# FFN output product: seven products of halves for 16 of a group's 22 chunks

**Profiler page.** How to read it: one execution, slowest core, us unless ns; L and a number is a source line. 1 busy time by engine, 2 the same in 40 slices (tenths; PEclk the granted TensorE clock), 3 DMA queues, 4 the chain that set the end, 5 groups by cost and what they waited for, 6 DMA issues and landing times.

```text
span 4959.8 us, 66879 instructions; the slowest of 8 cores (4944.2 to 4959.8 us)
## 1 busy us (share of the span) xinstructions
PE 4757.3 (96%) x24932; PEld 2463.3 (50%) x24932; DVE 2593.3 (52%) x3435; ACT 1107.1 (22%) x1837; POOL 443.0 (9%) x420
## 2 busy tenths in 40 slices
PE   5999999999989999999989999999999899999996
PEld 3886887564434444444434444444444344444443
DVE  6541553288974653255266415526888546514534
ACT  3320332221121221022232102221211222202211
POOL 0001000001001000100000010010000000011000
PEclk9999999999999999999999999999999999999998
DMA  8669877947629977976998997689565596688675
GB/s 154 73 75 179 126 86 120 197 58 85 81 36 178 180 90 102 187 93 81 239 164 141 174 193 96 81 161 170 65 81 64 86 232 94 84 162 137 89 140 120
DMA packets 795434, 614.28 MB, mean 124 GB/s; under 512 B 13936, under 2 KB 736880, under 8 KB 795120
## 3 DMA queue, kind: packets, MB, share of 16 engines
q0 software_dynamic: 729600, 370.17, 62.6%
q1 hardware_dynamic: 65520, 239.83, 14.6%
HBM read 885.20 MB, written 94.90 MB: 198 GB/s over the span
## 4 chain that ended last, share of the span: by engine, by line
PE 93%; DMA 3%; DVE 2%; issue 1%; ACT 1%; DVEq 0%; ACTq 0%; POOLq 0%
PE bank L349 49%; PE bank L414 39%; PE bank L364 3%; DMA ring<-ffn_w_in 2%; DMA ring<-ffn_w_out 1%; PE bank L532 1%; PE bank L513 1%; DVE H L1093 0%; DVE BIG L1072 0%; DVE BIG L1086 0%; PE bank L379 0%; DVE ACC L1373 0%; DVE BIG L1111 0%; DVE ACC L1022 0%; DVE H L1399 0%
## 5 line engine op out<-in xcount | busy, mean ns | idle before, releaser
L349 PE MATMUL bank<-BIG,ring 128*128 128x512 bf16 (+1 forms) x8384 | 1683.5, 363 | 18.9 <-DMA ring<-ffn_w_out 6.9
L349 PEld LDWEIGHTS bank<-BIG,ring 128*128 128x128 bf16 x8384 | 822.0, 98 | 874.6 <-issue 33.5
L349 PE MATMUL bank<-H,ring 128*128 128x512 bf16 (+1 forms) x4352 | 873.2, 363 | 21.2 <-DVE BIG L1256 10.2
L1187 DVE SCALAR_TENSOR_TENSOR SG<-bank,SG 128x512 f32<-128x512 f32 (+1 forms) x336 | 198.9, 638 | 1035.1 <-PE bank L349 961.6
L768 ACT ACTIVATE BIG<-bank 128x512 f32<-128x512 f32 (+1 forms) x600 | 309.0, 515 | 1595.5 <-PE bank L414 1285.8
L349 PEld LDWEIGHTS bank<-H,ring 128*128 128x128 bf16 x4352 | 427.5, 98 | 463.0 <-issue 23.9
L414 PE MATMUL bank<-H,BIG 128*128 128x512 bf16 (+1 forms) x3200 | 602.8, 342 | 34.6 <-ACT BIG L768 23.6
L414 PE MATMUL bank<-H,ring 128*128 128x512 bf16 (+1 forms) x3200 | 591.1, 338 | 7.5 <-ACT bank L806 7.5
L414 PE MATMUL bank<-BIG,ring 128*128 128x512 bf16 (+1 forms) x3200 | 591.1, 338 | 0.0
L1227 DVE SCALAR_TENSOR_TENSOR BIG<-BIG,CST 128x1024 f32<-128x1024 f32 x480 | 578.5, 1277 | 0.0
L1161 DVE TENSOR_TENSOR bank<-bank,BIG 128x512 f32<-128x512 f32 (+1 forms) x200 | 119.2, 596 | 690.4 <-ACT BIG L768 690.4
(11 more groups left out here) (94 smaller groups left out, 2208.6 us busy)
## 6 DMA issues: line engine op xcount, KB each, us to landing
ring<-ffn_w_in POOLq DMA_DIRECT2D x176, 1024.0 KB, 11.7
ring<-ffn_w_out POOLq DMA_DIRECT2D x64, 1024.0 KB, 14.7
SG<-x SPq DMA_DIRECT2D x120, 512.0 KB, 7.9
x<-SG SPq DMA_DIRECT2D x116, 512.0 KB, 8.0
ring<-w_in POOLq DMA_DIRECT2D x56, 1024.0 KB, 11.4
ring<-ffn_w_out POOLq DMA_DIRECT2D x64, 384.0 KB, 13.5
BIG<-x SPq DMA_DIRECT2D x40, 512.0 KB, 16.0
SG<-xT SPq DMA_DIRECT2D x34, 512.0 KB, 9.0
```

The source lines that it names most:

```text
L349: ins = e.matmul(banks[d][:, 0:hi - lo], w[:, kc, m * 128:(m + 1) * 128], rhs(k)[:, lo:hi], start=(k == 0), stop=(k == nkc - 1))
L1187: e.scalar_tensor_tensor(out=x[:, a:z], in0=banks[d][:, 0:z - a], scalar=scale, in1=x[:, a:z], op0=ALU.mult, op1=ALU.add).then_inc(*B.put( ...
```

**Timings so far.**

| what | value |
|---|---|
| time, median of 3 runs | 4962.71 us (4960.49 to 5284.04) |
| profiled execution's own time | 4961.22 us |
| its span, slowest core | 4959.8 us (other cores from 4944.2) |
| TensorE (PE) busy | 4757.3 us, 96% |
| VectorE (DVE) busy | 2593.3 us, 52% |
| ScalarE (ACT) busy | 1107.1 us, 22% |
| granted TensorE clock, mean | 0.983 to 0.986 of full speed |
| moved by DMA queues | 614.28 MB, 124 GB/s |

**Reference program.**

```python
def swiglu_ffn(h, w_in, w_out):          # D_MODEL 2048, D_FF 5632
    gate, up = jnp.split(h @ w_in, 2, axis=-1)
    return (jax.nn.silu(gate) * up) @ w_out

x = x + 0.5 * swiglu_ffn(rmsnorm(x, ffn1_norm), ffn1_w_in, ffn1_w_out)
x = x + mixer_block(rmsnorm(x, mix_norm), ...)
x = x + 0.5 * swiglu_ffn(rmsnorm(x, ffn2_norm), ffn2_w_in, ffn2_w_out)
return rmsnorm(x, final_norm)
```

**Patch.** In each of the eight output stages, block 0 of 8 stays as it was. In blocks 1 to 7, chunks 0 to 15 of the 22 go through seven products of halves, with the same four roles of banks; chunks 16 to 21 are added plainly to the same banks (`more`). The sums of activations S1, S3 and S4 go to buffers that are idle in that stage: TMP, RS and ACC2 (laid next to each other now) in group 0, E1 to E3 in group 1. S7 and S6 are written in place. The snapshots of B and D are scaled by -0.5 and added to `x`; the four quarters of the result are added by VectorE. As E1 to E3 lie where the next tile's input was loaded during the last output stage, 11 of these loads are issued after the stage.

```diff
@@ tensor: ffn_out
-            for cb in range(8):
-                product(((f, "y", g), cb), 2 * GB, lambda k: ACTB[:, k, :], pieces, ready if cb == 0 else None)
+            product((y, 0), 2 * GB, lambda k: ACTB[:, k, :], pieces, ready)
+            base = B.nxt
+            held = {}
+
+            def more(key, r, m, h, name):
+                cb, q = key[1:]
+                terms(key, r, held[cb, 6][1][:, 0:2 * GB - 16, m * 128:(m + 1) * 128],
+                      lambda k: ACTB[:, 16 + k, hv.cols(h, q)], hv.n, False, True, name)
+
+            def tail(key):
+                cb, q = key[1:]
+                more(key, "X", 0, 0, "11")
+                more(key, "Y", 1, 1, "22")
+                if q == hv.nq - 1:
+                    s_prod.put(("slot", held[cb, 6][0]), 0)
+
+            prev = None
+            for s, (cb, q) in enumerate(hv.out_steps()):
...
+                if q == 0:
+                    held[cb, 16] = slot()
+                n, w = held[cb, 16]
+                if s == 0:
+                    e.wait_ge(*s_op[y, "S4"])
+                free_role(key, "D")
+                terms(key, "D", w[:, 8:16, 128:256], lambda k: S4[:, k, hv.own(q)], hv.n, True, False, 4)
+                if s == 0:
+                    e.wait_ge(*s_op[y, "S3"])
+                free_role(key, "B")
+                terms(key, "B", w[:, 0:8, 0:128], lambda k: S3[:, k, hv.own(q)], hv.n, True, False, 3)
+                if prev is not None:
+                    tail(prev)
+                e.wait_ge(*B.read((key, "B"), "m3"))
+                e.wait_ge(*s_ws[y, cb, "c"])
+                terms(key, "B", WS[p][0], lambda k: ACTB[:, 8 + k, hv.cols(1, q)], hv.n, False, False, 5)
+                e.wait_ge(*B.read((key, "D"), "x"))
+                e.wait_ge(*s_ws[y, cb, "b"])
+                terms(key, "D", WS[p][1], lambda k: ACTB[:, k, hv.cols(0, q)], hv.n, False, False, 2)
+                e.wait_ge(*s_ws[y, cb, "a"])
...
+                terms(key, "X", WS[p][2], lambda k: S1[:, k, hv.own(q)], hv.n, False, False, 1)
+                if q == 0:
+                    held[cb, 6] = slot()
+                e.wait_ge(*B.read((key, "B"), "c12"))
+                more(key, "B", 0, 1, "12")
+                e.wait_ge(*B.read((key, "D"), "c21"))
+                more(key, "D", 1, 0, "21")
+                e.wait_ge(*B.read((key, "X"), "y"))
+                e.wait_ge(*s_ws[y, cb, "e"])
...
+                terms(key, "X", w[:, 8:16, 0:128], lambda k: ACTB[:, 8 + k, hv.cols(0, q)], hv.n, False, False, 7)
+                e.wait_ge(*s_ws[y, cb, "d"])
...
+                terms(key, "Y", w[:, 0:8, 128:256], lambda k: ACTB[:, k, hv.cols(1, q)], hv.n, False, False, 6)
+                if q == hv.nq - 1:
+                    s_prod.put(("slot", n), 0)
+                prev = key
+            tail(prev)
@@ vector: ffn_out
+            for s, (cb, q) in enumerate(steps):
+                key = (y, cb, q)
+                share(key, hv)
+                if prev is not None:
+                    finish(prev)
...
+                if cb < 7:
+                    weight_sums((y, cb + 1), "cbaed" if hv.nq == 1 else ("cba", "ed")[q])
+                if acc is not None and q == 0:
+                    acc.flush()
+                    if cb > 1 and side is not None:
+                        side(cb - 2)
+                for m in range(2):
+                    x, h = home(2 * cb + m)
+                    c = hv.cols(m, q)
+                    e.wait_ge(*s_ld[h][y, 2 * cb + m])
+                    e.wait_ge(*B.read((key, "BD"[m]), ("c12", "c21")[m]))
+                    e.tensor_tensor(out=x[:, c], in0=SN[1 + m][:, hv.own(q)], in1=x[:, c], op=ALU.add).then_inc(
+                        *s_less.put((key, m)))
+                quarter(key, "B", 0, 1, "12")
+                quarter(key, "D", 1, 0, "21")
+                prev = key
@@ scalar: ffn_out
+            for cb, q in hv.out_steps():
+                key = (y, cb, q)
+                e.wait_ge(*s_prod[key, 3])
+                snap(hv, key, "B", "m3", 0)
+                e.wait_ge(*s_prod[key, 5])
+                if prev is not None:
+                    e.wait_ge(*s_less[prev, 1])
+                snap(hv, key, "B", "c12", 1, -0.5)
+                e.wait_ge(*s_prod[key, 2])
+                snap(hv, key, "D", "c21", 2, -0.5)
+                e.wait_ge(*s_prod[key, 1])
+                x_to_y(hv, key)
@@ sync
-                e.wait_ge(*s_act[f, NB - 1])
-                for j in range(1, 12):
-                    load_input(t + 1, home_n, j, ((t + 1, 1), "n"))
```

More of the change, by code:

```diff
@@ L147, in emit_program @@
     ONES = sb("ONES", [128, 128], F32)
-    TMP = [sb(f"TMP{i}", [128, WCOL], F32) for i in range(4)]
-    RS = sb("RS", [128, WCOL], F32)
+    TMPS = sb("TMP", [128, 4, WCOL], F32)
+    TMP = [TMPS[:, i, :] for i in range(4)]
+    RSA = sb("RS", [128, 2, WCOL], F32)
+    RS, ACC2 = RSA[:, 0, :], RSA[:, 1, :]
     ACC = sb("ACC", [128, WCOL], F32)
-    ACC2 = sb("ACC2", [128, WCOL], F32)
     GH = sb("GH", [128, 8, HALO], F32)
@@ L222, in added @@
     def added(key, j, i):
+        if len(key) == 3 and j >= 2:
+            return B.read(((key, j // 2, Halves(key[0]).nq - 1), "XY"[j % 2]), "c")
         return B.read(((key, j // 2), j % 2, i))
@@ L250, in steps, with out_steps @@
                     for q in range(self.nq)]
+        def out_steps(self):
+            return [(cb, q) for cb in range(1, 8) for q in range(self.nq)]
     def roles(key, p, base):
@@ L296, in emit_program @@
                 for cb in range(8):
-                    w_blocks(f"ffn{half}_w_out", 2 * GB, cb * 256, 2 * GB * g)
+                    w_blocks(f"ffn{half}_w_out", 2 * GB, cb * 256, 2 * GB * g, (((tile, half), "y", g), cb))
             if half == 2:
@@ L403, in ffn_plain, with terms, free_role @@
                     after0()
+        def terms(key, r, wt, rhs, n, start, stop, name):
+            d, _ = B.at[key, r]
+            nk = wt.shape[1]
+            for k in range(nk):
+                ins = e.matmul(banks[d][:, 0:n], wt[:, k, :], rhs(k), start=(start and k == 0),
+                               stop=(stop and k == nk - 1), skip_group_check=True)
+            ins.then_inc(*s_prod.put((key, name)))
+        def free_role(key, r):
+            if B.before((key, r)) is not None:
+                e.wait_ge(*B.before((key, r)))
         def ffn_seven(f, g):
@@ L409, in ffn_seven @@
             held = {}
[L411 to L416, removed]
             def tail(key):
@@ L442, in ffn_seven @@
                     e.wait_ge(*s_op[f, "S4"])
[L443 to L445 removed]
+                free_role(key, "D")
+                terms(key, "D", w[:, 8:16, 128:256], lambda k: E3[:, k, hv.own(q)], hv.n, True, False, 4)
                 if first:
                     e.wait_ge(*s_op[f, "S3"])
[L448 to L450 removed]
+                free_role(key, "B")
+                terms(key, "B", w[:, 0:8, 0:128], lambda k: E2[:, k, hv.own(q)], hv.n, True, False, 3)
                 if prev is not None:
@@ L456, in ffn_seven @@
                     e.wait_ge(*s_copied[f, "B22"])
-                seven(key, "B", WS[p][0], lambda k: H[:, 8 + k, hv.cols(1, q)], False, True, 5)
+                terms(key, "B", WS[p][0], lambda k: H[:, 8 + k, hv.cols(1, q)], hv.n, False, True, 5)
                 e.wait_ge(*B.read((key, "D"), "x"))
@@ L474, in mixer @@
+            tail(prev)
+            s_prod.put(((y, 7), 1), 0)
+            B.nxt = (base + 4 * (len(hv.out_steps()) % 2)) % NBANK
         def mixer(t, pieces, mid):
@@ L633, in sync @@
                 e.wait_ge(*s_prod[(((0, 2), "y", 1), 7), 1])
-                load_input(t, home_n, 0, (f, "n"))
+                for j in range(12):
+                    load_input(t, home_n, j, (f, "n"))
                 e.wait_ge(*s_sq[(0, 2), 15])
@@ L761, in ffn_in, with snap, x_to_y @@
             e.copy(out=H[:, 0:8, hv.whole(0)], in_=XN[:, 0:8, hv.whole(0)]).then_inc(*s_copied.put((f, "B11")))
+        def snap(hv, key, r, part, sn, scale=1.0):
+            d, _ = B.at[key, r]
+            e.activation(out=SN[sn][:, hv.own(key[-1])], in_=banks[d][:, 0:hv.n], func=AF.Copy,
+                         scale=scale).then_inc(*B.put((key, r), part))
+        def x_to_y(hv, key):
+            if B.before((key, "Y")) is not None:
+                e.wait_ge(*B.before((key, "Y")))
+            dx, dy = B.at[key, "X"][0], B.at[key, "Y"][0]
+            e.activation(out=banks[dy][:, 0:hv.n], in_=banks[dx][:, 0:hv.n], func=AF.Copy).then_inc(
+                *B.put((key, "X"), "y"))
         def ffn_seven(f, g):
             hv = Halves(f)
[L766 to L769, removed]
             def gate(key, m, h, r=None):
@@ L811, in y_of, with finished, out_stage, ffn_out @@
             return (key, "y") if key[0] == "x" else (key, "y", 1)
-        def out_stage(key, home, pieces, gain, hkey, lo=HALO, side=None):
-            for cb in range(8):
[L815 to L822, removed]
```

(143 more changed lines are left out.)

47 lines of the change are left out of this document (26 added, 21 removed).

**After the run.** New time over old: 1.0084, so slower.

| | before | changed |
|---|---|---|
| time, median of 5 runs | 4964.47 us | 5014.45 us |
| profiled span, slowest core | 4959.8 us | 5012.9 us |
| ratio | 1 | 1.0084, 95% interval 1.0062 to 1.0107 |
| TensorE busy | 4757.3 us | 4696.7 us |
| VectorE busy | 2593.3 us | 2972.7 us |

The changed kernel is slower by 0.8%, though TensorE is busy for 60.6 us less. Times and ratios of the experiments are of runs in which neither die of four cores had a lower granted clock than the other; of the first and third experiment there was one such run each and of the fifth two, so these have no interval, and in the first and third the stages and spans are read from the cores of the die that was not slowed.

What follows compares the result with a forecast made beforehand. TensorE was taken to bound the kernel; 96 - 20 - 55 - 16 gave 5 us net gain, taken as 11 us because a less loaded DMA may land sooner: 4952 us, range 4905 to 5005 us.

Steps and rivals of the forecast that it cites:

- The saving: Blocks with seven products: 73 us saved in six stages of 512 columns, 24 us in the first half's two.
- 2 us had been allowed: Starts and ends of the eight output stages: 2 us lost each, 16 us in all.
- The main cause: Output stages: a chain through VectorE and the weight ring, costing 20 us with 512 columns and 55 us in the first half.
- the loss of this half: First tile's first half: the loop spans one block, 22 to 25 us instead of 18.0 in some ten blocks; 55 us lost.
- 13 + 2 + 2 us and 5 us of products after: First half's one-block loop: its summands, with 5 us of products last, for about 22 to 25 us per block.
- a less loaded DMA may land sooner: Weight loads: possible earlier landing, the reason for taking 11 us net gain instead of the summed 5 us.
- hide behind two plain blocks: Change of tiles: the next tile's later input loads hide behind two plain blocks of 55 us.
- the 20 us for all stages of 512 columns: Six stages of 512 columns: nothing to 2 us lost per block to the chain, 20 us in all.
- The loop over two blocks: Stages of 512 columns: load about 15 us plus 17 to 22 us, against 34.6 us.
- 96 us gained: All eight output stages: total saving on TensorE from fewer or cheaper products, 96 us.
- 91 us lost: Output stages: losses of 20 us with 512 columns, 55 us in the first half, 16 us at starts and ends.
- The strongest rival to the forecast: Output stages: loads land in 20 us beside the stores, every block waits, kernel 5010 us; no separate chance given.

Runs made afterwards that it cites:

- the first: Changed kernel, with the next block's weight sums moved behind the evictions only in the first half of the first tile: 4933.29 us.
- third experiment: Changed kernel, with the plain output product back in the two output stages of the first tile's first half: 4941.38 us.
- the fifth: Changed kernel, with the plain output product back only in the last output stage of the first tile: 5001.46 and 5009.63 us.

**Why the prediction was wrong.**

**The forecast.** It said 4952 us, 11 us faster, within 4905 to 5005; measured were 5014.45 us, slower by 0.8% (1.0062 to 1.0107). The sign, the size and the range were missed.

**The saving was right where nothing waits.** Matmuls of 512 columns were taken at 216 ns, so 8 of 88 less should save 1.7 us a block, 12.1 us a stage. The three output stages without an accumulator gained 11.0, 10.8 and 11.0 us, with the input product behind them, and 560 of the new matmuls ran in 121.04 us. About 1 us a stage goes at the start, where the first snapshot is waited for; 2 us had been allowed.

**The main cause was named, and sized too small.** The measured outcome comes from the two output stages of the first tile's first half: 197 us each instead of 157.5. With the input product between them, which took 2.6 us more, that is +82 us, more than the whole net loss of 53 us; the other six stages, with what lies around them, gained 28 us together. The mechanism is the one forecast. The slot of the weight ring that holds a block's 16 chunks comes free at the end of a block, the load for the block after next starts there, and VectorE, which works in order, waits for it in the first of the next block's two sub-steps, ahead of evictions and of the shared sum that TensorE needs. With the weight sums moved behind the evictions in all stages and nothing else changed, the second of these stages fell from 197.2 to 146.9 us and the whole kernel to 0.9908 (0.9888 to 0.9929) of the kernel before, while the loads took no less time than before (16.6 us). Moved in this half alone, it brought the kernel to 4933.29 us. With these two stages put back to plain products they took 157.5 us again, and the kernel 4941.38 us.

**The term that was mis-sized is the loss of this half:** 55 us were forecast, at 22 to 25 us ("13 + 2 + 2 us and 5 us of products after") instead of 18.0 us in some ten blocks. Measured were 27.3 us a block, and TensorE waited for VectorE's share six times in each of the two stages.
- The landing was taken as 13 us, with no row for it: the loads of two plain stages of 512 columns had taken 15.0 and 15.7 us, and that a less loaded DMA may land sooner was a hope. The DMA did carry less (128 instead of 162 GB/s), but in the first of the two stages the load still took 15.7 us. Another 0.8 us went between a block's last product and the start of its load. In the second stage the load took 13.6 us, and there the two adds of the accumulator, 1.2 us each, stand in the chain as well; the sum for this half had left them out. The periods of the second stage came to 27.2 to 28.6 us.
- The 44 matmuls behind the wait took 6.7 us and not 5.0. In every block TensorE had idled for some 7 us, and the first 15 matmuls behind such a wait took 231 ns each at a granted clock of 0.50 (1.2 GHz). The mean granted clock of these blocks was 0.87 to 0.88; without the wait it was 1.00 (2.4 GHz) and a matmul took 113 ns. The Trainium skill, "TensorE: Matmul & The Clock Gate", section "HAM oscillation — how this bites in real kernels", describes this: waits for loads between short groups of matmuls bring the clock down again in each round. The trace agrees, with 0.50 after the wait in place of 1.00.
- In sum, the forecast for this half was 24 us saved and 55 us lost, a net loss of 31 us; the net loss measured was 82 us.

**The second miss: the change of tiles.** The next tile's input, now loaded after the first tile's last output stage, was said to hide behind two plain blocks. The late loads alone, put into the kernel before, lengthened the stretch around the change of tiles by some 8 us in the median of the cores. And the last output stage of the first tile, for which at most 2 us a block had been allowed out of the 20 us for all stages of 512 columns, lost its saving of 12 us and as much again: with that stage alone put back to plain products the stretch took 248.1 us instead of 260.6 us in the median of the cores, and the kernel 5001.46 and 5009.63 us in its two runs. The forecast took loads of 15 to 15.7 us for all six stages of 512 columns, but in this one they had already taken 25.8 us in the kernel before. The loop over two blocks, forecast at 32 to 37 us against 34.6 us of products, took 43.2 and 45.1 us here: loads of 16.3 and 19.5 us, then some 12 us in which VectorE and ScalarE work for the weight sums, two accumulators and the snapshot, then 13 to 14 us of products. With the weight sums moved behind the evictions, the chain of this stage runs through the store and the load of the stream `x` instead, which has only two tiles there (14.2 of 21.3 us a block); in the changed kernel it isn't shown that these set the pace.

**A smaller miss.** The first output stage with an accumulator in the second tile was to gain 12 us less its waits; with the plain products behind it, it gained 1.0 us. The stage gained 6.8 us, and what follows lost 5.7 us, 3.9 us of it a wait for the mixer's first weights.

**The range** was built around a sum in which 96 us gained stood against 91 us lost. An error of an eighth in either turns the sign. The strongest rival to the forecast had every block waiting for loads of 20 us, and 5010 us, near the result. That nearness is luck: loads of 13.6 to 16 us in two stages were enough, and in three of the other six stages TensorE did not wait for loads.

**What to carry to other kernels.**

When an in-order engine has a wait for a load, everything that stands behind it in program order is part of that load's chain. Ask for each wait which other engine needs the next instructions, and put the wait behind them. The same wait in the same place cost almost nothing in three stages where the chain spanned two blocks, and 9 us a block where it closed within one: count the blocks between a slot's release and the first instruction that is blocked by its reload. Then add up what stands in the chain in each stage by itself: with longer loads and two accumulators the two-block chain took 43 to 45 us instead of 34.6 us. The Trainium skill, "DMA: Bandwidth & Descriptors", section "Rules for kernel authors", has the same advice: issue a load early, compute, and wait on its semaphore late; moving the wait alone took the changed kernel from 1.0084 to 0.9908 of the kernel before. And a cheaper product pays only where TensorE sets the pace: look at each stage, and leave the plain form where the stage is held by something else.

**What the runs showed of the hardware that was not expected.**

- Between 128 and 174 GB/s the time of a load hardly followed the mean rate of the DMA. A load of 1024 KB took 15.7 us to land (median) in a stage that moved 167 GB/s, 15.7 and 13.6 us in the two that moved 128 GB/s, 16.6 us in one that moved 171 GB/s and 13.8 us in one that moved 174 GB/s. In the stage with the most traffic, 231 GB/s in the kernel before, it took 25.8 us.
- Short waits cost twice. 40 us of idle time in a stage of 197 us went with a granted clock of 0.90, so that TensorE was busy for 157 us with products that took 145 us at a granted clock of 1.00.
